# Eight pages of a gather moved into the stage before, the rest in bursts of twelve, and some branch products moved ahead of a stage border

### What does this kernel compute?

```python
h = xn @ w_in                                   # r,k,v,... of A; q,k,v of B; q,k,v of C; gates
o_a, wkv = rwkv7_mix(pa, ...)                   # delta rule over chunks, then a group norm and a gate
k_all = concat([cache_sb_k[page_table], k_b]); v_all = ...
z = q_b @ k_all.T * d**-0.5 + bias              # stick breaking, s < t only
log_keep = log_sigmoid(-z)
att = exp(log_sigmoid(z) + cumsum_reverse(log_keep) - log_keep)
o_b = att @ v_all
o_c, new_wins = dilated_mixture(q_c, k_c, v_c, win_bufs)
merged = (gates[0] * (o_a @ w_branch_a) + gates[1] * (o_b @ w_branch_b)
          + gates[2] * (o_c @ w_branch_c))
x = x + merged @ w_out
x = x + (silu(conv(rmsnorm(x) @ w_up)) ...) @ w_down
```

### What does the change do?

In the projection GpSimd, after its last weight split and once the scratch tensor `room` is free, gathers pages 0 to 7 into `room`. The stick-breaking stage keeps its own tiles in the `windows` space instead, and gathers the other 24 pages in two bursts of twelve. The page scores are placed after the sums of iterations 4 and 7, and what follows them (evictions, softplus) one iteration sooner. In the delta finish TensorE makes the b and c branches of tiles 0 to 3 (tile 0 ahead of the variance product, the others last), the variance product comes ahead of the last gate product, VectorE multiplies the results by their gates and adds them into `m2`; the dense stage makes only the a branch of these four tiles and adds it.

```diff
+HELD = (SEQ // P) * 2 * P + 3 * SBH * (HALO + MINE) + NPAGE // 2 * SBH * NQ
...
+            g.early = g.room[:, :, :].rearrange("p k n -> p (k n)")[:, 0:8 * 512].rearrange("p (n k) -> p n k", n=8)
...
-                    with nc.sbuf_tensor("windows", [P, 8, 512], F32, side="right") as g.held:
+                    with nc.sbuf_tensor("windows", [P, HELD], F32, side="right") as g.held:
...
+                g.m2 = upper.enter_context(nc.sbuf_tensor("m2", [P, KT, W], F32, side="right"))
# stage_project, GpSimd
                 for m in range(4, 2 * NTILE):
                     weights(m)
+                eng.wait_ge(s["idx"], 1)
+                eng.wait_ge(s["k2"], 2 * PAIRS)
+                for n in range(NPAGE // 4):
+                    eng.indirect_dma_start(g.early[:, n, :], None, a["pool"],
+                                           bass.IndirectOffsetOnAxis(ap=g.rows[:, n:n + 1], axis=0)).then_inc(g.s_early, 16)
# stage_stick_breaking
-        room = g.room[:, :, :].rearrange("p k n -> p (k n)")
+        room = g.held
...
-        order = [... for j in reversed(range(QUADS))]
+        order = [... for j in reversed(range(1, QUADS))]
-        quarter = lambda j: left[:, NGRP * (j - 1):NGRP * j, :] if j else g.held[:, :, :]
+        quarter = lambda j: left[:, NGRP * (j - 1):NGRP * j, :] if j else g.early
-        BURST = 8
+        BURST = 12
...
-        EVICT, SOFT = (5, 8), (7, 10)
-        turns = {(5, 0): (0,), (8, 1): (1,)}
+        EVICT, SOFT = (4, 7), (6, 9)
+        turns = {(4, 1): (0,), (7, 1): (1,)}
...
+                eng.wait_ge(g.s_early, 16 * NGRP)
                 for m, n in enumerate(order):
...
                     eng.wait_ge(s["bx" if half else "bn"], 1)
+                    eng.wait_ge(g.s_early, 16 * NGRP)
                     for k in range(BURST):
-                        eng.wait_ge(s_pg[k], 16 * (half + 1) * NPAGE // 2 // BURST)
+                        eng.wait_ge(s_pg[k], 16 * (half + 1) * len(order) // 2 // BURST)
# stage_delta_finish
+FIRST_TILE = (0, 3, 5)
+SUMMED = 4
...
+                def branch(f):
+                    eng.wait_ge(g.s_b[f // 2], 16)
+                    if f >= 2:
+                        eng.wait_ge(s["m"], f - 1)
+                    for i in (1, 2):
+                        for k in range(3 - i):
+                            o = FIRST_TILE[i] + k
+                            mm = nc.tensor.matmul(g.ps[:, 3 + f % 2, (i - 1) * W:i * W], g.wb[:, o, f * P:(f + 1) * P], g.branches[:, o, :],
+                                                  start=(k == 0), stop=(k == 2 - i))
+                    mm.then_inc(s["bc"], 1)
                 nc.tensor.matmul(g.ps[:, 0, 0:PAIRS * W], g.blk, flat(oa), start=True, stop=True).then_inc(s["mean"], 1)
+                branch(0)
+                eng.wait_ge(s["sq"], 1)
+                nc.tensor.matmul(g.ps[:, 2, 0:PAIRS * W], g.blk, flat(sq), start=True, stop=True).then_inc(s["vs"], 1)
                 for k in range(KT):
                     mm = nc.tensor.matmul(g.ps[:, GB, 2 * W:3 * W], g.wo[:, last, k, :], g.xg[:, k, :], start=(k == 0), stop=(k == KT - 1))
...
                 mm.then_inc(s["g"], 1)
-                eng.wait_ge(s["sq"], 1)
-                nc.tensor.matmul(g.ps[:, 2, 0:PAIRS * W], g.blk, flat(sq), start=True, stop=True).then_inc(s["vs"], 1)
+                for f in range(1, SUMMED):
+                    branch(f)
...
# stage_delta_finish, VectorE (the last gate's eviction moves behind the two passes over om)
+                def merge(f):
+                    eng.wait_ge(s["bc"], f + 1)
+                    V_.tensor_tensor(part[:, f % 2], g.gate[:, 1:3, f, :], g.ps[:, 3 + f % 2, 0:2 * W].rearrange("p (i n) -> p i n", n=W),
+                                     ALU.mult).then_inc(s["m"], 1)
+                    eng.wait_ge(s["m"], f + 1)
+                    V_.tensor_tensor(g.m2[:, f, :], part[:, f % 2, 0, :], part[:, f % 2, 1, :], ALU.add)
+                merge(0)
...
+                for f in range(1, SUMMED):
+                    merge(f)
# stage_dense
-                    for i in range(3):
+                    for i in range(1 if f < SUMMED else 3):
...
+                    if f < SUMMED:
+                        V_.tensor_tensor(mix[:, f % 2, :], gate[:, 0, f, :], g.ps[:, 4 + f % 2, 0:W], ALU.mult).then_inc(s["m"], 1)
+                        eng.wait_ge(s["m"], f + 1)
+                        V_.tensor_tensor(m2[:, f, :], m2[:, f, :], mix[:, f % 2, :], ALU.add).then_inc(s["mix"], 1)
+                        return
```

More of the change, by code:

```diff
@@ L252, in build @@
         g.s_win = nc.alloc_semaphore("windows")
+        g.s_early = nc.alloc_semaphore("early_pages")
         g.s_out = [nc.alloc_semaphore(f"w_out{t}") for t in range(KT)]
@@ L270, in build @@
                         stage_project(g)
-                    with nc.sbuf_tensor("windows", [P, 8, 512], F32, side="right") as g.held:
-                        g.wk, g.wv = (g.held[:, :, :].rearrange("p n k -> p (n k)")[:, i * NCLS * P:(i + 1) * NCLS * P].rearrange("p (n k) -> p n k", k=P)
+                    with nc.sbuf_tensor("windows", [P, HELD], F32, side="right") as g.held:
+                        g.wk, g.wv = (g.held[:, i * NCLS * P:(i + 1) * NCLS * P].rearrange("p (n k) -> p n k", k=P)
                                       for i in range(2))
@@ L286, in build @@
                 stage_dense(g)
-        nc.clear_and_free_semaphores([g.stored, g.s_win, *g.s_out, *g.s_b])
+        nc.clear_and_free_semaphores([g.stored, g.s_win, g.s_early, *g.s_out, *g.s_b])
         nc.all_engine_barrier()
@@ L787, in stage_stick_breaking @@
         NGRP = NPAGE // QUADS
-        order = [NGRP * j + c for half in (1, 0) for c in range(NGRP // 2 * half, NGRP // 2 * half + NGRP // 2) for j in reversed(range(QUADS))]
+        order = [NGRP * j + c for half in (1, 0) for c in range(NGRP // 2 * half, NGRP // 2 * half + NGRP // 2) for j in reversed(range(1, QUADS))]
         left = sb("pages", [P, NPAGE - NGRP, 512])
-        quarter = lambda j: left[:, NGRP * (j - 1):NGRP * j, :] if j else g.held[:, :, :]
+        quarter = lambda j: left[:, NGRP * (j - 1):NGRP * j, :] if j else g.early
         BB, BT, BN, BV, BO = 7, 0, 2, 3, 4
-        BURST = 8
+        BURST = 12
         names = ("qz", "qc", "bz", "bq", "bc", "bv", "bn", "bs", "bx", "bl", "tot", "off", "neg", "barg", "bat", "bam", "bt", "btc", "bvd", "bos", "bot", "hc",
@@ L1899, in stage_delta_finish @@
         om, sq, gate, var = (sb(n, [P, PAIRS, W]) for n in ("om", "sq", "gate", "var"))
-        names = ("gp", "ge", "gs", "w", "lg", "mean", "om", "sq", "vs", "va", "rt", "g", "chain")
+        part = sb("part", [P, 2, 2, W])
+        names = ("gp", "ge", "gs", "w", "lg", "mean", "om", "sq", "vs", "va", "rt", "g", "bc", "m", "chain")
         s = {n: g.sem(f"df_{n}") for n in names}
@@ L1944, in _ @@
                 V_.scalar_tensor_tensor(out=om[:, :, :], in0=three(0), scalar=-1.0 / HD, in1=oa, op0=ALU.mult, op1=ALU.add).then_inc(s["om"], 1)
-                eng.wait_ge(s["gp"], 1)
-                V_.tensor_tensor(g.gate[:, :, KT - 1, :], g.ps[:, GB, 0:3 * W].rearrange("p (i n) -> p i n", i=3),
-                                 g.inv[:, W0:T].rearrange("p (a n) -> p a n", a=1).broadcast_to([P, 3, W]), ALU.mult).then_inc(s["ge"], 1)
+                def merge(f):
[5 more added lines that the diff above has]
+                merge(0)
                 eng.wait_ge(s["rt"], 1)
@@ L1953, in _ @@
                 link(ins)
+                eng.wait_ge(s["gp"], 1)
+                V_.tensor_tensor(g.gate[:, :, KT - 1, :], g.ps[:, GB, 0:3 * W].rearrange("p (i n) -> p i n", i=3),
+                                 g.inv[:, W0:T].rearrange("p (a n) -> p a n", a=1).broadcast_to([P, 3, W]), ALU.mult).then_inc(s["ge"], 1)
                 eng.wait_ge(s["g"], 1)
@@ L1968, in stage_dense @@
     NWT, NPS = 14, 4
-    first_tile = (0, 3, 5)
     units = [("out", t) for t in range(KT)] + [("up", j) for j in range(FT)] + [("down", t) for t in range(KT)]
@@ L1990, in stage_dense @@
         wt = sb("wt", [P, NWT, KT, P])
-        m2, n2 = (sb(n, [P, KT, W]) for n in ("m2", "n2"))
+        m2, n2 = g.m2, sb("n2", [P, KT, W])
         a2 = sb("a2", [P, FT, W])
@@ L2067, in branch @@
                         eng.wait_ge(s["m"], f - 1)
-                    for i in range(3):
+                    for i in range(1 if f < SUMMED else 3):
                         for k in range(3 - i):
-                            o = first_tile[i] + k
+                            o = FIRST_TILE[i] + k
                             mm = nc.tensor.matmul(g.ps[:, 4 + f % 2, i * W:(i + 1) * W], g.wb[:, o, f * P:(f + 1) * P], g.branches[:, o, :],
```

### What did one profiled run look like?

How to read it: one execution, slowest core, us unless ns; L and a number is a source line. 1 busy time by engine, 2 the same in 40 slices (tenths; PEclk the granted TensorE clock), 3 DMA queues, 4 the chain that set the end, 5 groups by cost and what they waited for, 6 DMA issues and landing times. The chain is left out here.

```text
span 779.2 us, 18352 instructions; the slowest of 8 cores (755.6 to 779.2 us)
## 1 busy us (share of the span) xinstructions
PE 685.2 (88%) x7926; PEld 626.2 (80%) x7926; DVE 331.4 (43%) x819; ACT 246.6 (32%) x491; POOL 150.0 (19%) x240
## 2 busy tenths in 40 slices
PE   4969999999889776478996999999998799999995
PEld 4859989998789644244796988999987799999995
DVE  3433554645344366114434243446442523555401
ACT  5463462442341245123111433233321223333200
POOL 2132332232234346100001000000000002444200
PEclk9878888889899969668997898699999899999999
DMA  8311212111112355229272604100002666888830
GB/s 236 127 52 57 63 57 72 55 54 56 55 55 60 81 150 149 68 97 310 89 195 65 254 30 141 54 31 32 31 30 96 179 263 206 279 279 261 272 115 30
DMA packets 37385, 93.22 MB, mean 120 GB/s; under 512 B 5092, under 2 KB 13924, under 8 KB 37256
## 3 DMA queue, kind: packets, MB, share of 16 engines
q1 hardware_dynamic: 33272, 82.70, 33.1%
q0 software_dynamic: 2560, 8.39, 3.9%
q10 hardware_dynamic: 1472, 0.95, 0.6%
HBM read 90.48 MB, written 4.28 MB: 122 GB/s over the span
## 5 line engine op out<-in xcount | busy, mean ns | idle before, releaser
L181 PE MATMUL ps<-pj_xx,pj_wh 128*128 128x344 f32 (+4 forms) x360 | 126.2, 351 | 21.0 <-DVE pj_xx L644 10.8
L182 PE MATMUL ps<-pj_xx,pj_wh 128*128 128x344 f32 (+4 forms) x360 | 122.2, 339 | 0.0
L183 PE MATMUL ps<-pj_xx,pj_wl 128*128 128x344 f32 (+4 forms) x360 | 121.8, 338 | 0.0
L175 POOL TENSOR_TENSOR pj_wl<-pj_wt,pj_wh 128x512 fp32r<-128x512 f32 x52 | 75.7, 1477 | 167.3 <-ACT pj_wh L544 167.3
L181 PEld LDWEIGHTS ps<-pj_xx,pj_wh 128*128 128x128 f32 x360 | 75.6, 210 | 27.5 <-issue 24.2
L2060 PE MATMUL ps<-de_n,de_wt 128*128 128x138 f32 x704 | 83.2, 280 | 0.0
L2060 PEld LDWEIGHTS ps<-de_n,de_wt 128*128 128x128 f32 x704 | 83.1, 189 | 0.0
L182 PEld LDWEIGHTS ps<-pj_xx,pj_wh 128*128 128x128 f32 x360 | 75.9, 211 | 0.9
L183 PEld LDWEIGHTS ps<-pj_xx,pj_wl 128*128 128x128 f32 x360 | 75.8, 211 | 0.0
L544 ACT CAST pj_wh<-pj_wt 128x512 fp32r<-128x512 f32 x52 | 30.5, 615 | 44.3 <-PE ps L183 39.8
L2060 PE MATMUL ps<-de_a,de_wt 128*128 128x138 f32 x352 | 42.7, 280 | 0.0
(11 more groups left out here) (374 smaller groups left out, 1250.7 us busy)
## 6 DMA issues: line engine op xcount, KB each, us to landing
de_wt<-in_w_up SPq DMA_DIRECT2D x44, 512.0 KB, 5.2
pj_wt<-in_w_in SPq DMA_DIRECT2D x52, 256.0 KB, 3.1
de_wt<-in_w_down SPq DMA_DIRECT2D x16, 512.0 KB, 4.9
dc_gt<-in_w_in SPq DMA_DIRECT2D x12, 512.0 KB, 9.8
wo<-in_w_in SPq DMA_DIRECT2D x12, 512.0 KB, 10.1
wo<-in_w_out SPq DMA_DIRECT2D x8, 512.0 KB, 3.4
avt<-in_xT SPq DMA_DIRECT2D x6, 516.0 KB, 11.7
wb<-in_wbr SPq DMA_DIRECT2D x4, 768.0 KB, 10.4
```

What stands on the lines that cost most here:

```text
L175: return eng.tensor_tensor(dst.bitcast(F32R), x, xh, ALU.subtract)
L181: nc.tensor.matmul(out, wh, xl, start=start, stop=False)
L182: nc.tensor.matmul(out, wh, xh, start=False, stop=False)
L183: return nc.tensor.matmul(out, wl, xh, start=False, stop=stop)
```

### How long did it take before?

| what | value |
|---|---|
| time, median of 3 runs | 773.46 us (772.68 to 774.12) |
| the profiled execution's own time | 781.03 us |
| its span on the slowest core (core 6) | 779.2 us |
| spans of the eight cores | 755.6 to 779.2 us |
| TensorE busy (share of the span) | 685.2 us (88%) |
| VectorE busy | 331.4 us (43%) |
| ScalarE busy | 246.6 us (32%) |
| GpSimd busy | 150.0 us (19%) |
| DMA moved | 93.22 MB, mean 120 GB/s |

### What did the forecast say?

It took the gather of pages to bound the stick-breaking loop. From 773.5 it took 11.5 for the page wait and 3.5 for earlier scores, and added 1.5 for the dense stage: 760.0 us, range 756.0 to 766.0.

### What happened to the run time?

New time over old: 0.9875, so faster.

Over all its 20 runs the changed kernel's median is 775.04 us and that of the kernel before 776.45 us; many runs of both were disturbed by a lower clock on some cores, so the comparison is the ratio of the undisturbed ones: 0.9875, 95% interval 0.9841 to 0.991. On the 773.46 us of before that is 763.8 us: 9.7 us gained (7.0 to 12.3) where 13.5 were forecast. In its seven runs under 770 us core 1 or core 3 ended last each time, 5.3 to 15.9 us behind the last of cores 4 to 7. In the profiled execution of after (788.18 us, span 786.4 on core 0) cores 0, 1, 4 and 5 ran from the up projection on at a granted clock of 0.82 to 0.84 and took 157 to 159 us for it, where the others took 135; only what lies ahead of it is read.

What follows compares the result with a forecast made beforehand.

Steps and rivals of the forecast that it cites:

- The wait for the pages goes: Stick-breaking loop: eight early gathers cost nothing, the last page lands at 300.4 instead of 319.0, saving 11.5 us.
- The early gathers did not put off the stage: Projection's end: the feared opposite, early gathers holding its barrier for 10 us, giving 775 with the dense loss; slower 0.05.
- All of it lies on the chain: Stick-breaking stage: the savings of 11.5 us and 3.5 us both count in full towards the kernel's time.
- the page wait: Eighth iteration of the stick-breaking loop: TensorE's 11.52 us without work before the second page scores; 11.5 us go.
- asking sooner: Stick-breaking loop: both score sets one iteration sooner, the first into idle time, the second softplus forward; estimated 3.5 us.
- 1.5 us are lost in the dense stage: Delta's end into the dense stage: it starts some 1.5 us later, and the work saved there becomes a wait.
- the three merges of branch products: Delta's end on VectorE: a product and an add each, 0.8 apiece, 2.4 us in all, about 0.9 given back.
- a wait for the load of x: Dense stage: the first sum onto x waits for a load issued at the stage's start, so cheaper branches save nothing.

### Why was the prediction wrong on one die and right on the other?

- **The wait for the pages goes: right.** It forecast that eight early gathers fit behind the projection's last split and that two bursts of twelve land some 36 us into the stage, in place of a wait of 11.52 us before the second set of page scores. The gathers kept that pace (1.25 us from issue to issue, 3.58 between bursts). The wait is 2.12 us on core 4 and nothing on core 0. The early gathers did not put off the stage: it began at 247.1 to 250.9 us on cores 0 to 5, before at 249.1 to 251.8, though on cores 1 to 3 they brought a late update of 6.0 to 6.4 us of waiting into the projection.
- **"All of it lies on the chain": the step that failed.** It counted 11.5 us for the page wait and 3.5 for asking sooner, 15 in all, from one core's rows, for all cores. Cores 0 to 3 gained only 5.4 to 6.5 us in the stick-breaking stage, cores 4 to 7 17.7 to 20.3. The main cause: on cores 0 to 3 TensorE's semaphore updates reach VectorE late while the gathers land, and VectorE, then ScalarE and TensorE stand still for it, 11.7 to 15.2 us per core in the changed kernel. With the stage's gathers left out these cores take 46.7 to 49.2 us in place of 61.4 to 63.0, with as many bytes as plain loads 46.2 to 47.2, and the fastest runs of these two kernels took 750.22 and 750.85 us, where the change's ratio of 0.9875 gives 763.8.
- **On the other die the waits went as counted.** On cores 4 to 7 TensorE's idle time in the stage fell by 14.2 to 16.4 us, close to the 15, and on cores 0 to 3 by only 2.7 to 5.0. The rest of the gain on cores 4 to 7 is TensorE's busy time, 2.7 to 4.9 us shorter, at a granted clock of 0.86 where it had been 0.77 to 0.82. The forecast had nothing for that.
- **Why the trace before could have told.** The late waits were there already, 4.3 to 8.5 us on cores 0 to 3, with bursts of eight. The loop there asked later for the last pages, so the wait for these was shorter: 6.0, 0, 5.5 and 3.1 us, beside 10.0 to 12.3 on cores 4 to 7. Both dies were done with the page scores at about the same time (58.2 to 60.9 us into the stage), which hid the difference. The rows of core 6, the slowest, have no late wait. Taking the page wait away made the late updates the end. That the longer bursts lengthened them is likely but not shown apart: with bursts of six, on another chip, no late wait in the stage was over 2.7 us, but the pages came later again.
- **"1.5 us are lost in the dense stage": wrong in sign, right in part of the mechanism.** The forecast was that the three merges of branch products put off the dense stage by 1.5 us and that the work saved there turns into a wait for the load of x. The merges took 2.38 us on core 0, where 2.4 was estimated, but the dense stage began only 0.2 to 1.0 us later into the delta finish than before. The sum onto x does wait for its load, 2.5 to 8.5 us on the eight cores (6.06 on core 0); before, four of them waited, 2.6 to 6.5. From the dense stage's first product to the output projection it took 10.1 to 11.8 us in place of 14.5 to 15.8. With this part of the change alone the stretch from the delta finish to the up projection took 41.2 us at the median in place of 43.5.
- **The sum.** Forecast 773.5 to 760.0, 13.5 gained; the ratio gives 9.7 (7.0 to 12.3). That 763.8 is not far from 760.0 is luck: the forecast's 15 us came on four cores, but not on the four that set the time. On cores 0 to 3 the trace has some 6 us of the gain in the stage and on average 0.25 in the delta finish and the start of the dense stage. The rest was not traced to a stage; the profiles are of one execution each.
- **What the Trainium skill says of it.** The Trainium skill, SBUF — State Buffer, in "SBUF: two separate sides", has VectorE's two-port operations lock GpSimd out, so that its descriptors come late. That is not what happens here: in the 8.18 us for which VectorE stands idle on core 1, GpSimd goes on issuing, one gather each 1.22 us, to the burst's end. The Trainium skill, Perfetto Trace Analysis, in "Summary: the profiler window per engine type", counts TensorE's recorded end as an estimate and leaves the semaphore's way out of the window. The trace agrees with the caution, an update seen up to 11 us after the recorded end. Whether the product or only its update was late stays open. On core 0 two later sets of products are recorded as started 4.9 and 2.8 us before the update of an earlier one, which speaks for the update.

### What carries over to other kernels?

Before counting a removed wait in full, look at the same stretch on all cores, not only on the slowest: a wait that ends at the same time on every core can hide another one on some of them, which then sets the end. Where rows gathered by index arrive beside a loop that hands work from TensorE to VectorE many times, look for waits that no instruction ends, and compare with plain loads of as many bytes. The length of the bursts is worth a try there: here six of ten late waits ended when a burst had landed, and with bursts of six none in the stage was over 2.7 us.

### What did the runs show of the hardware that was not expected?

While pages were gathered by index, the semaphore updates of TensorE were seen late on the four cores of one die, by up to 9.6 us of waiting (core 3 of the changed kernel), and on time on the other die. Updates held for different products came through together: on core 0 three of them within 0.15 us. In the profiles of the kernels before and after and of four further variants these were cores 0 to 3; in those of two variants on another chip, cores 4 to 7. Plain loads of 24 neighbouring pages in place of the gathered ones, from SyncE or from GpSimd, at 330 GB/s in one stretch, delayed none. Why one die only, and why only gathers, was not found.
